# Decayed keys in one VectorE pass, pooling gathered in the last head, and other fill between the heads of a hybrid HGRN2 layer

### What is the reference?

```python
def trunk_layer(x, mod, s0_fwd, s0_bwd, grid, lb, norm1_g, w_in, hgrn_norm_g, w_branch_a,
                pool_w, pool_scale, w_branch_b, w_out, norm2_g, w_ffn_in, w_ffn_out):
    B, T, _ = x.shape
    shift1, scale1, gate1, shift2, scale2, gate2 = [m[:, None, :] for m in jnp.split(mod, 6, axis=-1)]
    h = rmsnorm(x, norm1_g) * (1.0 + scale1) + shift1
    zq, zf_fwd, zf_bwd, zi, zog, zpool, zga, zgb = jnp.split(h @ w_in, SPLITS, axis=-1)
    o_a, S_f, S_b = hgrn2_branch(zq, zf_fwd, zf_bwd, zi, zog, lb, hgrn_norm_g, s0_fwd, s0_bwd)
    pm = pool_minus_self_2d(zpool) if grid else pool_minus_self_1d(zpool)
    o_b = jnp.einsum('btgc,gcd->btgd', pm.reshape(B, T, N_POOL_GROUPS, POOL_GROUP), pool_w)
    o_b = o_b.reshape(B, T, D_B) * pool_scale
    merged = jax.nn.sigmoid(zga) * (o_a @ w_branch_a) + jax.nn.sigmoid(zgb) * (o_b @ w_branch_b)
    x = x + gate1 * (merged @ w_out)
    h2 = rmsnorm(x, norm2_g) * (1.0 + scale2) + shift2
    g_part, u_part = jnp.split(h2 @ w_ffn_in, 2, axis=-1)
    x = x + gate2 * ((jax.nn.silu(g_part) * u_part) @ w_ffn_out)
    return x, S_f, S_b
...
    def gate(zf, lbd):
        f = lbd + (1.0 - lbd) * jax.nn.sigmoid(zf.astype(jnp.float32))
        return heads(jnp.log(f)), heads(1.0 - f)
...
    def step(S, inp):                       # k = 1 - f, b = cumulative sum of log f
        qt, kt, vt, gt = inp
        b = jnp.cumsum(gt, axis=-2)
        o_inter = jnp.einsum('bhtd,bhde->bhte', qt * jnp.exp(b), S)
        diff = b[:, :, :, None, :] - b[:, :, None, :, :]
        decay = jnp.exp(jnp.where(lower, diff, -jnp.inf))
        scores = jnp.einsum('bhtd,bhsd,bhtsd->bhts', qt, kt, decay)
        o_intra = jnp.einsum('bhts,bhse->bhte', scores, vt)
        b_last = b[:, :, -1, :]
        S_new = jnp.exp(b_last)[..., None] * S + jnp.einsum(
            'bhsd,bhse->bhde', kt * jnp.exp(b_last[:, :, None, :] - b), vt)
        return S_new, o_inter + o_intra
```

### Which lines change?

- `kT`, the decayed keys, was made on GpSimd in two passes (`kk`: 1 - f; then times the exponential). Now VectorE makes it in one pass, (1 - sigmoid) times the exponential, and the factor 1 - lb enters as ln(1 - lb) in the bias of that exponential.
- `nm` on VectorE becomes an item of its own, `on`, placed later than ScalarE's part; `rstd` has a column range for each token group instead of two turns.
- `zp` is spread over the three transitions between heads, three items in each, ahead of both transposes; the tenth stands behind them.
- `p1` and `p2` (pooling) stand in and behind head 3, between merge projections `mg` of blocks 0 and 1.
- Modulation blocks 7 to 11 come later, 10 and 11 inside the merge; blocks 9 to 11 and the merge blocks get other slots.
- `tr` and `sc` use the two PSUM banks of `u` instead of the three of `g`.
- The scaling of the final states on GpSimd is five tensor_scalar instructions in place of one broadcast multiply.

```diff
--- before.py
+++ after.py
@@ -119,30 +119,35 @@
     zp = [("zp", i) for i in range(NT)]
     p1 = [[("p1", g, tg) for tg in range(3)] for g in range(4)]
     p2 = [[("p2", g, tg) for tg in range(3)] for g in range(4)]
-    fill1 = [zp[0:3], zp[6:8], p1[0] + [("ada", 7)]]
-    fill2 = [zp[3:6], zp[8:10] + [("pf", 3, 0)], p2[0] + p1[1] + [("ada", 8)] + p2[1]]
     for hh in range(3):
         nx = hh + 1
-        order += [("u", hh, 0, 0), ("u", hh, 0, 1), ("st", hh, 0)]
-        order.append(("pf", nx, 0) if nx != 3 else ("ada", 5))
-        order += [("u", hh, 1, 0), ("u", hh, 1, 1), ("st", hh, 1), ("pf", nx, 1),
-                  ("u", hh, 2, 0), ("u", hh, 2, 1), ("st", hh, 2), ("pf", nx, 2)]
+        on = [[("on", hh - 1, tg)] if hh >= 1 else [] for tg in range(3)]
+        order += [("u", hh, 0, 0), ("u", hh, 0, 1), ("st", hh, 0)] + on[1] + [("pf", nx, 0)]
+        if hh == 2:
+            order.append(("ada", 5))
+        order += [("u", hh, 1, 0), ("u", hh, 1, 1), ("st", hh, 1)] + on[2] + [("pf", nx, 1)]
+        order += [("u", hh, 2, 0), ("u", hh, 2, 1), ("st", hh, 2), ("pf", nx, 2)]
+        order += [("gl", nx), ("end", hh)] + [("pq", nx, tg) for tg in range(3)]
+        order += [("gs", nx, 0), ("gs", nx, 1), ("po", hh, 0), ("po", hh, 1), ("ge", nx, 0), ("po", hh, 2), ("nm", hh, 0)]
+        order += zp[3 * hh:3 * hh + 2] + [("ge", nx, 1), zp[3 * hh + 2], ("nm", hh, 1)]
         if hh == 2:
             order.append(("ada", 6))
-        order += [("gl", nx), ("end", hh)] + [("pq", nx, tg) for tg in range(3)]
-        order += [("gs", nx, 0), ("gs", nx, 1), ("po", hh, 0), ("po", hh, 1), ("ge", nx, 0), ("nm", hh, 0), ("po", hh, 2)]
-        order += fill1[hh] + [("tr", nx, 0, 0), ("tr", nx, 0, 1)] + [("sc", nx, tg, 0) for tg in range(3)]
-        order += [("nm", hh, 1), ("ge", nx, 1), ("nm", hh, 2)]
-        order += fill2[hh] + [("tr", nx, 1, 0), ("tr", nx, 1, 1)] + [("sc", nx, tg, 1) for tg in range(3)]
-    order += [("u", 3, 0, 0), ("u", 3, 0, 1), ("st", 3, 0), ("mg", 0, 0), ("u", 3, 1, 0), ("u", 3, 1, 1), ("st", 3, 1),
-              ("mg", 0, 1), ("u", 3, 2, 0), ("u", 3, 2, 1), ("st", 3, 2), ("mg", 0, 2), ("ada", 9), ("ada", 10)] + p1[2]
-    order += [("end", 3), ("po", 3, 0), ("po", 3, 1), ("nm", 3, 0), ("po", 3, 2), ("nm", 3, 1)] + p2[2]
-    order += [("nm", 3, 2)] + p1[3] + [("mg", 1, 0)] + p2[3] + [("mg", 1, 1), ("mg", 1, 2), ("ada", 11)]
+        order += [("tr", nx, 0, 0), ("tr", nx, 0, 1)] + [("sc", nx, tg, 0) for tg in range(3)]
+        order += [("tr", nx, 1, 0), ("tr", nx, 1, 1)] + [("sc", nx, tg, 1) for tg in range(3)]
+        order += [("on", hh, 0), ("nm", hh, 2)]
+    order += [zp[9], ("u", 3, 0, 0), ("u", 3, 0, 1), ("st", 3, 0), ("on", 2, 1), ("mg", 0, 0), ("u", 3, 1, 0), ("u", 3, 1, 1),
+              ("st", 3, 1), ("on", 2, 2)] + p1[0] + [("u", 3, 2, 0), ("u", 3, 2, 1), ("st", 3, 2)] + p2[0] + p1[1]
+    order += [("mg", 0, 1)] + p2[1] + [("ada", 7), ("mg", 0, 2), ("ada", 8), ("end", 3), ("po", 3, 0), ("po", 3, 1), ("nm", 3, 0),
+                                      ("po", 3, 2), ("nm", 3, 1), ("on", 3, 0)] + p1[2]
+    order += [("nm", 3, 2), ("on", 3, 1), ("on", 3, 2), ("mg", 1, 0)] + p2[2] + [("mg", 1, 1)] + p1[3]
+    order += [("mg", 1, 2)] + p2[3] + [("ada", 9)]
     for n_ in range(8):
         for tg in range(3):
             if n_ >= 2:
                 order.append(("mg", n_, tg))
             order.append(("mb", n_, tg))
+        if n_ in (4, 6):
+            order.append(("ada", 8 + n_ // 2))
     for tg in range(3):
         wo = [("wo", n2, tg) for n2 in range(8)]
         order += wo[0:2]
@@ -164,8 +169,8 @@
 
 PSUM_OF = {"ada": 1, "rms": 1, "rb": 1, "v": 1, "zp": 1, "zog": 3, "pf": 2, "pq": 1, "tr": 1, "sc": 1, "u": 1, "po": 1,
            "nm": 1, "p1": 1, "p2": 1, "mg": 2, "mb": 2, "wo": 1, "ff": 2, "fo": 1}
-POOL_OF = {"rb": "r", "wo": "l", "ff": "l", "fo": "l", "u": "u", "pf": "g", "pq": "g", "tr": "g", "sc": "g", "po": "o", "nm": "u", "zp": "g", "p1": "g", "p2": "g"}
-PSUM_POOL = lambda it: "g" if (it[0] == "ada" and it[1] >= 4) or (it[0] == "mg" and it[1] < 2) else POOL_OF.get(it[0], "all")
+POOL_OF = {"rb": "r", "wo": "l", "ff": "l", "fo": "l", "u": "u", "pf": "g", "pq": "g", "tr": "u", "sc": "u", "po": "o", "nm": "u", "zp": "g", "p1": "g", "p2": "g"}
+PSUM_POOL = lambda it: "g" if (it[0] == "ada" and 4 <= it[1] < 10) or (it[0] == "mg" and it[1] < 2) else POOL_OF.get(it[0], "all")
 BANKS = {"u": (0, 1), "g": (2, 3, 4), "o": (5, 6, 7), "all": tuple(range(8)), "l": tuple(range(7)), "r": (7,)}
 GRP = ((0, 1, 2, 3), (4, 5, 6, 7), (8, 9))
 
...
@@ -410,12 +416,16 @@
         add_block("zp", w_zp_d, 1)
         add_block(("h", 2), w_head_d[2], 2)
         add_block(("h", 3), w_head_d[3], 0)
-        for b in range(5, 12):
-            add_block(("ada", b), w_ada_d[b], 1 + b % 2)
+        for b in range(5, 8):
+            add_block(("ada", b), w_ada_d[b], 2)
+        add_block(("ada", 8), w_ada_d[8], 1)
+        add_block(("ada", 9), w_ada_d[9], 3)
         add_block(("m", 0), w_mrg_d[0], 0)
         add_block(("m", 1), w_mrg_d[1], 1)
         add_block(("m", 2), w_mrg_d[2], 3)
-        late = [(("m", n_), w_mrg_d[n_]) for n_ in range(3, 8)] + [(("o", b), wout_d[b]) for b in range(2)]
+        late = [(("m", 3), w_mrg_d[3]), (("m", 4), w_mrg_d[4]), (("ada", 10), w_ada_d[10]), (("m", 5), w_mrg_d[5]),
+                (("m", 6), w_mrg_d[6]), (("ada", 11), w_ada_d[11]), (("m", 7), w_mrg_d[7])]
+        late += [(("o", b), wout_d[b]) for b in range(2)]
         late += [(("f", b), wffin_d[b]) for b in range(11)] + [(("fo", b), wffout_d[b]) for b in (6, 7)]
         for b in range(6):
             add_block(("fo", b), wffout_d[b], 4 + b)
@@ -535,7 +545,7 @@
                     tiles = range(8) if part == 0 else range(8, NT)
                     ptb = bank_for(it, 0).bitcast(BF16)
                     pe.wait_ge(v_set, 1)
-                    pe.wait_ge(p_kd, 2 * hh + dr + 1)
+                    pe.wait_ge(v_kd, 2 * hh + dr + 1)
                     for i in tiles:
                         o = (i - 8 * part) * 128
                         ins = pe.transpose(ptb[:, o:o + 128], kT[:, dr, i * 128:(i + 1) * 128], identb[:])
...
@@ -758,13 +767,14 @@
                     _, hh, dr = it
                     act.wait_ge(v_bb, 2 * hh + dr + 1)
                     act.wait_ge(a_lf, 2 * hh + dr + 1)
-                    act.activation(LFt[:, dr, 8:8 + T], BBt[:, dr, :], AF.Exp, bias=0.0,
+                    act.wait_ge(a_lno, 1)
+                    act.activation(LFt[:, dr, 8:8 + T], BBt[:, dr, :], AF.Exp, bias=lnom[:, dr * 4 + hh:dr * 4 + hh + 1],
                                    scale=-1.0 if dr == 0 else 1.0).then_inc(a_ex, 1)
                     if hh >= 1:
                         act.wait_ge(p_mc, 2 * hh)
                         act.wait_ge(v_S, 20 * hh)
                         act.wait_ge(p_sb, 18 * hh)
-                        act.wait_ge(p_end, 2 * hh)
+                        act.wait_ge(p_end, 10 * hh)
                     last_of = BBt[:, 0, :].rearrange("p (c t) -> p c t", t=CH)[:, :, CH - 1]
                     act.wait_ge(p_lm, 2 * hh + dr + 1)
                     act.activation(ein[:, dr, :], lin[:, dr, :], AF.Exp, bias=0.0, scale=1.0).then_inc(a_cs, 1)
@@ -791,14 +801,15 @@
                     act.activation(sqb[:, tg, 0:n], ps_of(it, 0)[:, 0:n], AF.Square, bias=0.0,
                                    scale=1.0).then_inc(a_osq, 1)
                 elif kind == "nm":
-                    n, r = TGS[it[2]][1], N[it] % 2
+                    _, hh, tg = it
+                    t0, n, g = TGS[tg]
                     act.wait_ge(t_full, full(it, 0))
-                    if N[it] > 2:
-                        act.wait_ge(v_on, N[it] - 2)
-                    act.activation(rstd[:, r, 0:n], ps_of(it, 0)[:, 0:n], AF.Ln, bias=EPS,
+                    if hh >= 1:
+                        act.wait_ge(v_on, N[("on", hh - 1, tg)])
+                    act.activation(rstd[:, t0:t0 + n], ps_of(it, 0)[:, 0:n], AF.Ln, bias=EPS,
                                    scale=1.0 / 128).then_inc(a_ors, 1)
                     act.wait_ge(a_ors, 2 * N[it] - 1)
-                    act.activation(rstd[:, r, 0:n], rstd[:, r, 0:n], AF.Exp, bias=0.0, scale=-0.5).then_inc(a_ors, 1)
+                    act.activation(rstd[:, t0:t0 + n], rstd[:, t0:t0 + n], AF.Exp, bias=0.0, scale=-0.5).then_inc(a_ors, 1)
                 elif kind == "p2" and it[2] == 2:
                     g = it[1]
                     for tg in range(3):
...
@@ -840,7 +851,9 @@
             dve.tensor_tensor(lb1[:], lb0[:], lb1[:], ALU.subtract).then_inc(v_lbd, 1)
             dve.wait_ge(a_lb, 1)
             dve.tensor_scalar(omlb[:], lbc[:], -1.0, 1.0, ALU.mult, ALU.add).then_inc(v_om, 1)
-            dve.tensor_scalar(nomlb[:], lbc[:], 1.0, -1.0, ALU.mult, ALU.add).then_inc(v_om, 1)
+            dve.tensor_scalar(omc[:], lbc[:], -1.0, 1.0, ALU.mult, ALU.add).then_inc(v_om, 1)
+            dve.wait_ge(v_om, 2)
```

(80 more changed lines are left out.)

### Where does the old version spend its time?

How to read it: one execution, slowest core, us unless ns; L and a number is a source line. 1 busy time by engine, 2 the same in 40 slices (tenths; PEclk the granted TensorE clock), 3 DMA queues, 4 the chain that set the end, 5 groups by cost and what they waited for, 6 DMA issues and landing times.

```text
span 775.0 us, 11750 instructions; the slowest of 8 cores (759.1 to 775.0 us)
## 1 busy us (share of the span) xinstructions
PE 645.5 (83%) x3856; PEld 355.9 (46%) x3920; DVE 282.0 (36%) x469; ACT 252.5 (33%) x415; POOL 131.7 (17%) x169
## 2 busy tenths in 40 slices
PE   0043899979788396699999976999999999999995
PEld 0021445635455254255555443555555555444465
DVE  0005452474755753054344354412121212111433
ACT  0146752553545334212222456311111111112021
POOL 0000450855656442000000000000000000000000
PEclk9999999987767567699999988999999999999998
DMA  8894451730537777569344105466555342000203
GB/s 168 225 190 77 118 117 27 122 50 1 90 55 142 124 163 154 143 143 244 70 75 74 36 0 99 64 107 111 96 93 93 67 74 43 1 1 1 109 25 139
DMA packets 25514, 72.33 MB, mean 93 GB/s; under 512 B 3056, under 2 KB 12016, under 8 KB 21488
## 3 DMA queue, kind: packets, MB, share of 16 engines
q0 software_dynamic: 6912, 44.57, 34.1%
q1 hardware_dynamic: 18544, 27.01, 11.8%
HBM read 108.27 MB, written 7.86 MB: 150 GB/s over the span
## 4 chain that ended last, share of the span: by engine, by line
PE 75%; ACT 6%; DVE 6%; issue 5%; DMA 5%; SPq 3%; DVEq 0%; ACTq 0%; POOLq 0%
PE ps L467 42%; PE ps L662 12%; PE ps L638 5%; PE ps L517 4%; PE ps L647 4%; SPq L1110 3%; DMA pstr<-poolM 2%; ACT hT L716 2%; DVE ntmp L870 2%; PE ps L556 2%; DMA ring<-w_ada 1%; PE ps L554 1%; PE ps L613 1%; PE ps L481 1%; PE ps L505 1%
## 5 line engine op out<-in xcount | busy, mean ns | idle before, releaser
L467 PE MATMUL ps<-hT,ring 128*128 128x512 bf16 (+1 forms) x1784 | 347.0, 353 | 8.9 <-ACT hT L716 5.0
L467 PEld LDWEIGHTS ps<-hT,ring 128*128 128x128 bf16 x1824 | 182.1, 100 | 166.6 <-issue 38.1
L996 DVE TENSOR_TENSOR actT<-ps,silt 128x512 bf16<-128x512 f32 (+1 forms) x66 | 39.7, 602 | 146.9 <-PE ps L467 138.6
L830 ACT ACTIVATE silt<-ps 128x512 f32<-128x512 f32 (+1 forms) x66 | 34.6, 526 | 143.4 <-PE ps L467 142.9
L662 PE MATMUL ps<-actT,fow 128*128 128x512 bf16 (+1 forms) x390 | 71.7, 343 | 0.3
L989 DVE SCALAR_TENSOR_TENSOR xT<-ps,modT,xT 128x512 f32<-128x512 f32 (+1 forms) x48 | 31.3, 660 | 97.3 <-PE ps L662 72.9
L697 ACT ACTIVATE sqb<-xT 128x512 bf16<-128x512 f32 (+1 forms) x48 | 25.9, 555 | 110.1 <-DVE xT L989 75.6
L481 PE MATMUL ps<-scT,ring 128*128 128x2 bf16 x384 | 11.9, 165 | 53.3 <-ACT scT L672 38.5
L662 PEld LDWEIGHTS ps<-actT,fow 128*128 128x128 bf16 x396 | 38.7, 98 | 32.9
L647 PE MATMUL ps<-mergedT,ring 128*128 128x512 bf16 (+1 forms) x190 | 39.8, 373 | 1.3 <-DVE mergedT L980 1.2
L517 PE MATMUL ps<-ring,hT 128*128 128x512 bf16 x159 | 39.8, 413 | 0.1
(11 more groups left out here) (116 smaller groups left out, 648.3 us busy)
## 6 DMA issues: line engine op xcount, KB each, us to landing
ring<-w_ada POOLq DMA_DIRECT2D x12, 1024.0 KB, 11.0
ring<-wffin POOLq DMA_DIRECT2D x11, 1024.0 KB, 10.4
xT<-x SPq DMA_DIRECT2D x8, 1024.0 KB, 17.1
ring<-w_mrg POOLq DMA_DIRECT2D x8, 768.0 KB, 12.4
fow<-wffout POOLq DMA_DIRECT2D x6, 704.0 KB, 14.0
y<-xT SPq DMA_DIRECT2D x8, 512.0 KB, 3.4
ring<-w_head POOLq DMA_DIRECT2D x4, 768.0 KB, 9.5
invb<-invc SPq DMA_DIRECT2D x4, 640.0 KB, 17.5
```

The costliest lines, as they stand in the source:

```text
L467: ins = pe.matmul(pt[:, 0:n], w[:, kc, :], hT[:, kc, t0:t0 + n], start=kc == 0, stop=kc == KC - 1)
L830: act.activation(silt[:, N[it] % 2, 0:n], ps_of(it, 0)[:, 0:n], AF.Silu, bias=0.0, scale=1.0).then_inc(a_ff, 1)
L996: dve.tensor_tensor(actT[:, j, t0:t0 + n], ps_of(it, 1)[:, 0:n], silt[:, N[it] % 2, 0:n], ALU.mult).then_inc(v_act, 1)
```

### How long did it take before?

| | us |
|---|---|
| time, median of 3 runs | 771.94 (770.26 to 772.06) |
| the profiled execution, its own time | 776.61 |
| span of its slowest core (core 2) | 775.0 |
| spans of the 8 cores | 759.1 to 775.0 |
| TensorE busy | 645.5 (83%) |
| VectorE busy | 282.0 (36%) |
| ScalarE busy | 252.5 (33%) |
| GpSimd busy | 131.7 (17%) |

### What did the forecast say?

Waits around the heads, between about 160 and 340 us, were taken to hold the kernel. Removed waits of 27 us plus 4 us of clock, less 12 us given back, made -19 us from 771.94: 753 us, range 738 to 768.

### What happened to the run time?

Slower: a run takes 0.52% more time than it did.

The changed kernel takes 1.0052 times the time of the kernel before (95% interval 1.0033 to 1.0072): 775.65 and 776.49 us against a median of 772.0 us. Two further runs of it, 853.15 and 877.38 us, had one group of four cores at a much lower clock and are left out of the comparison. The forecast was 753 us; the kernel became slower.

What follows compares the result with a forecast made beforehand.

Steps and rivals of the forecast that it cites:

- Moving the pooling: Pooling behind the last head's chain, merge projections between its steps: removes nearly all of 10.7 us, about 9 of 10.2, 4 of 4.6.
- The keys on VectorE give 3 us: Decayed keys leave GpSimd: about 2 us on the path at each of three head transitions, half given back, 3 us.
- The estimate of 1.6 us for the pass: Decayed keys as one VectorE pass: 1.6 us, estimated from 660 ns for a 512-wide pass; GpSimd's pass takes 3.76 us.
- TensorE is granted more clock, 4 us: Between about 160 and 340 us, a steadier TensorE should be granted more clock, counted as 4 us gained.
- Merge weights cost 8 us: Merge block 2 loads only once modulation block 9 is used, 6 us; blocks 5 to 7 load one block ahead, 2 us.
- Pooling's waits in its new place cost 4 us: Pooling, moved behind the last head's chain, still waits there: 4 us given back.
- The fill ahead of both transposes: At the head transitions, fill ahead of both transposes and none between gives back half the keys' gain, leaving 3 us.
- It ends slower, at about 786 us: Merge blocks 2, 5, 6, 7 each waited for 8 us or more, half the removed waits back between heads; slower 0.09.

### Why was the prediction wrong?

**The main cause of the measured outcome is the PSUM banks of the key transposes.** The changed kernel took 1.0052 of the time before. With one edit, key transposes and scores put back into the three banks of the projections, it took 0.9842 (0.981 to 0.9873): 16 us less, which turns a loss into a gain of 12 us. The same edit in the opposite direction, on the kernel before, cost 1.98% (1.0172 to 1.0224). With the transposes alone put back and the scores left in two banks the changed kernel took 0.9847 (0.981 to 0.9883), so putting the transposes back is enough. The reverse, the scores alone back, was not run. The forecast named no bank at all: the sum lacked this term, although the diff has the line. That is the step that failed: a cost of 16 us was put at nothing.

The mechanism is one of buffer turns. Transposes, scores, state products and norms all took turns in two banks. A transpose had to wait until ScalarE had read a norm, and that read (it writes `rstd`) stands behind the second direction's exponentials in the new order: 9.9 us in three waits. A score had to wait until a group of transposed keys was copied out of its bank: 9.2 us in eight waits over four heads, 4.1 us for VectorE's copies and 5.1 us for ScalarE's. In the kernel before, transposes and scores used three banks, and the waits for VectorE's key copies were 2.3 us.

Idle time is two thirds of the cost. The rest is a slower TensorE. The rows below are core 6, from the first key transpose of head 0 to the last of head 3: first the changed kernel, then the same with three banks, then the kernel before, then that with two banks. The columns are the window, its length, busy us and instructions of TensorE, its weight loads, VectorE, ScalarE and GpSimd, then the granted clock, the DMA share and GB/s.

```profile
118.40:262.70 144.30, 117.66 (x824) 69.72 (x833) 81.38 (x137) 69.59 (x111) 67.64 (x107) 0.83 0.30 59
122.00:251.70 129.70, 112.71 (x825) 68.89 (x835) 80.82 (x137) 69.47 (x111) 68.65 (x107) 0.86 0.33 64
117.80:273.90 156.10, 126.60 (x949) 75.39 (x947) 92.16 (x145) 73.44 (x121) 86.12 (x100) 0.82 0.39 77
119.90:291.00 171.10, 131.97 (x948) 76.70 (x945) 92.86 (x145) 73.62 (x120) 85.52 (x99) 0.78 0.35 69
```

In the new order two banks make TensorE's idle time 9.6 us longer (26.6 instead of 17.0 us), and the same matmuls take 5.0 us more, at a granted clock of 0.83 instead of 0.86. In the old order it is again 9.6 us of idle time and 5.4 us of longer matmuls, at 0.78 instead of 0.82.

What the parts are worth, from the runs (factors are of the time of the kernel before, 772 us):

| part | from | factor |
|---|---|---|
| engine work: one-pass keys and the rest, old order and banks | measured alone | 0.9966 |
| new order and weight slots (and the banks of two modulation blocks) | 0.9842 / 0.9966 | 0.9876 |
| two banks for transposes and scores | 1.0052 / 0.9842 | 1.0213 |
| all three | measured | 1.0052 |

The trace of one core, core 6, shows the same by stages (us; the heads from the first key transpose of head 0 to the last of head 3, the merge from its first to its last branch matmul).

| kernel | heads | from there to the merge | merge |
|---|---|---|---|
| before | 155.9 | 53.8 | 86.4 |
| before, two banks | 170.9 | 53.2 | 86.4 |
| engine work alone | 154.9 | 51.9 | 86.2 |
| changed | 144.1 | 65.6 | 94.4 |
| changed, three banks | 129.5 | 57.8 | 96.0 |
| changed, early loads | 144.1 | 64.1 | 88.1 |
| changed, three banks and early loads | 129.7 | 64.5 | 88.1 |

The banks cost the heads 14.6 us in the new order and 15.0 us in the old. The early loads take 6.3 to 7.9 us out of the merge on this core. As the mean of the 8 cores they take out 4.1 us in the changed kernel and 6.2 us with three banks, and the stretch in front of the merge grows by 3.5 and 3.3 us. So half or more of their gain is given back, which core 6 of the changed kernel doesn't show. These are means of one execution of each kernel.

Now the steps of the forecast, one by one.

- *Moving the pooling takes about 24 us of waits for the pooling matrix, pmT (the pooled tokens) and obT (the pooling's output) off TensorE's path.* Right as a mechanism. On the slowest core of the kernel before these were 25.5 us; in the changed one a pmT wait of 2.7 us, another of 2.1 us and 0.8 us on obT are left. Work moved with it, which is why the stretch between heads and merge grew by 12 us in the table while the heads shrank. That stretch lost the wait for the pooling matrix (11.2 us on core 6) and got 8.7 us of others, 4.8 us on pmT and 3.9 us for merge block 1.
- *The keys on VectorE give 3 us: 6 us over three transitions, half of it given back by the new fill.* Not confirmed. With the engine work alone, in the old order, where nothing is given back by the fill, the kernel took 0.9966, 2.6 us less and not 6. Part of the gain may have gone to the state scaling on GpSimd, behind which ScalarE waited 4.1 to 5.3 us there. What the keys give by themselves was not measured, and that 2.6 is near 3 is luck. The estimate of 1.6 us for the pass was close, 1.48 us measured.
- *TensorE is granted more clock, 4 us.* Not there in the changed kernel. TensorE's busy time, as the mean of the 8 cores, was 643.5 us before and 643.8 us after; without cores 2 and 3, which had less clock than the others in the profiled execution before (0.917 and 0.913), it was 641.4 and 643.7 us. The granted clock rose where the pooling had been and fell in the first transition. The bank waits are part of that: with three banks core 6 has 0.83 in 150 to 190 us, against 0.79 with two and 0.91 before. From 100 to 300 us the cores had 0.78 to 0.84 before, 0.81 to 0.84 after, and 0.83 to 0.87 with three banks. What that rise is worth against the kernel before no run separates. On core 6, before:

```profile
150.00:190.00 40.00, 35.46 (x234) 20.13 (x232) 27.64 (x43) 22.55 (x37) 26.01 (x30) 0.91 0.19 40
230.00:280.00 50.00, 33.27 (x304) 22.04 (x303) 31.45 (x43) 21.58 (x35) 25.21 (x28) 0.67 0.68 143
```

and after, in the columns of the rows above:

```profile
150.00:190.00 40.00, 31.20 (x198) 18.42 (x200) 24.34 (x35) 21.29 (x34) 19.78 (x31) 0.79 0.30 64
230.00:280.00 50.00, 40.98 (x320) 24.73 (x321) 30.89 (x57) 25.18 (x39) 25.28 (x44) 0.83 0.60 114
```

  From 150 to 190 us TensorE works 31.20 instead of 35.46 us, and the clock granted is 0.79 instead of 0.91. From 230 to 280 us it works 7.7 us more, at 0.83 instead of 0.67.
- *Merge weights cost 8 us: 6 for block 2, 2 for blocks 5 to 7.* The sum was about right for the slowest core, partly by luck, for the blocks were others. TensorE waited 8.4 us there, for merge blocks 1 and 2 (3.90 and 4.47 us); by core it was 1.4 to 9.4 us. Block 1 had not been foreseen: it follows modulation block 8 in its slot. Blocks 5 to 7, one block ahead, were never waited for. With both loads started earlier the kernel took 0.9996, a gain of about 4 us and not 8; the pooling matrix was then waited for 4.0 us on the slowest core.
- *Pooling's waits in its new place cost 4 us.* Too low: 4.8 us on pmT and 2.1 us on gate evictions, 6.9 us. The chain of work in front of the longer pmT wait runs through a load of the pooling's inverse counts, 5.68 us on core 6.
- *The fill ahead of both transposes gives half of the keys' gain back, 3 us.* Probably too small. Even with three banks the transposes and the scores waited 9.2 us for evictions of the pooling projection, which stand behind exponentials on ScalarE (3.5 and 5.7 us in the slowest core of that run). Most of the gap may lie here between the forecast of 19 us and the 12 us that the change gives without its bank edit. That was read from waits and not shown by an edit of its own.
- *It ends slower, at about 786 us, if merge blocks 2, 5, 6 and 7 are each waited for 8 us or more and half the removed waits reappear between the heads, because the fill no longer separates the two directions.* It ended slower for another reason. Block 2 was waited for 4.47 us and the others not at all. Waits did come between the heads, 16.7 us for norms and key copies from 150 to 345 us. But they were for banks: with the same fill and three banks 1.9 us of such waits were left in all four heads, and the fill's own evictions cost 9.2 us.

Without the bank line the change would have ended inside the range of the forecast, 738 to 768 us: that kernel took 761.03 us.

### What carries over to other kernels?

Price every line of a diff that changes which buffers take turns, above all PSUM banks: list for each bank who fills it and who reads it, and where that reader stands in its own engine's order. When a wait of TensorE names a tile which the matmul doesn't read, look for a buffer that it needs. Here another buffer was the cure; an earlier read of the norm by ScalarE was not tried. Such waits can have a second price: beside 9.6 us of idle time the same matmuls took 5 us longer here. When a filler is moved to cover a long wait, look at what its eviction queues behind, and at which weight slot it held.

### What was not expected of the hardware?

- VectorE's query pass takes 1504 ns in the changed kernel, with no key pass on GpSimd, and took 3126 ns on average beside that pass in the kernel before. On core 6 of the kernel before, GpSimd's pass ran from 158.74 us for 4.86 us and the query pass from 161.09 us for 3.85 us, so it ended 1.3 us after GpSimd did.

```profile
158.74 4.86 POOL L1049 TENSOR_TENSOR kT<-kT,LFt 128x1280 bf16<-128x1280 bf16 x1 [1.57 <-ACT ein L770]
```

```profile
161.09 3.85 DVE L904 TENSOR_TENSOR qT<-q,BBt 128x1280 bf16<-128x1280 f32 x1
```

  The Trainium skill, page "SBUF — State Buffer", section "Who interferes with whom", says that VectorE and GpSimd share a pair of ports under an exclusive lock. The trace agrees: when the query pass began, GpSimd's had 2.5 us left, and 3.85 us is nearly the sum of these and its own 1.5 us.
- On GpSimd, scaling the final states in pieces of 128 columns takes 40 instructions of 793 ns on average, 31.0 us busy in all, where eight broadcast multiplies of 640 columns took 1258 ns each, 9.9 us busy. GpSimd is busy only 14% of the span, and with the engine work alone the kernel still gained. But ScalarE waited once behind these pieces in that kernel, for 4.1 to 5.3 us. In the changed kernel it has no such wait.
